# Head outputs turned back one projection later, with a denser second norm chain

### What is the reference?

```python
def mlstm_mixer(h, w_in, conv_w, conv_b, i_bias, f_bias, head_norm_w, w_out):
    proj = jnp.einsum('bsd,de->bse', h, w_in)            # q, k, v, o and the gates i, f
    qk = jax.nn.silu(causal_depthwise_conv(qk, conv_w, conv_b))
    ...
    _, hc = lax.scan(mlstm_chunk_step, init, ...)         # chunkwise matrix memory
    hs = hs * lax.rsqrt(jnp.mean(hs * hs, axis=-1, keepdims=True) + RMS_EPS)
    hs = hs.reshape(B, S, D) * head_norm_w
    gated = jax.nn.sigmoid(o_pre) * hs
    return jnp.einsum('bsd,de->bse', gated, w_out)

x = x + rmsnorm(y, mix_post_g[i])
hn = rmsnorm(x, ffn_pre_g[i])
y = sq_relu_mlp(hn, mlp_w1[i], mlp_w2[i])
x = x + rmsnorm(y, ffn_post_g[i])
```

### Which lines change?

The turn-back of head j-2 stands behind the first projection of step j (it was that of head j-1, behind the fourth), and goes to the fourth core bank instead of the first. The waits for the bank move accordingly: the numerators and the gate transposes wait for the gating, the first transposes no longer do. VectorE gates the head in step j too, and the output projections move one step on. In the second part of the norm chain of this stage two tiles stand in a slot where one stood, with fewer empty slots, and the chain starts three or four slots later.

```diff
 def heads_out(j):
-    return j // FT - 1 if j > FT and j % FT == 1 else None
+    return j // FT - 1 if j > FT and j % FT == 2 else None
...
-                "residual": {b + 8 + k: (k,) for k in range(KT)},
-                "square": {b + 9 + k: (k,) for k in range(KT)},
-                "add": {b + 10 + k: (k,) for k in range(KT)},
-                "root_pre": {b + 19: 1}, "recip_pre": {b + 20: 1},
-                "normed": {b + 21 + i: (2 * i, 2 * i + 1) for i in range(4)},
-                "high": {b + 22 + i: (2 * i, 2 * i + 1) for i in range(4)},
-                "low": {b + 23 + i: (2 * i, 2 * i + 1) for i in range(4)},
+                "residual": {b + 7 + i: (2 * i, 2 * i + 1) for i in range(4)},
+                "square": {b + 8 + i: (2 * i, 2 * i + 1) for i in range(4)},
+                "add": {b + 9 + i: (2 * i, 2 * i + 1) for i in range(4)},
+                "root_pre": {b + 14: 1}, "recip_pre": {b + 14: 1},
+                "normed": {b + 15 + i: (2 * i, 2 * i + 1) for i in range(4)},
+                "high": {b + 16 + i: (2 * i, 2 * i + 1) for i in range(4)},
+                "low": {b + 17 + i: (2 * i, 2 * i + 1) for i in range(4)},
...
-        LSTM_SLOTS = {3: lstm_slots(2), 4: lstm_slots(HEAD_BLOCKS * (HEADS + 1) + 1)}
+        LSTM_SLOTS = {3: lstm_slots(5), 4: lstm_slots(HEAD_BLOCKS * (HEADS + 2) + 1)}
...
 turn_gates(half), TensorE
                 if half:
-                    pe.wait_ge(hnorm_ready, HEADS * half)
+                    pe.wait_ge(gated_ready, HEADS * half)
 turn(j), TensorE
                 if j:
-                    pe.wait_ge(gated_ready, j)
                     pe.wait_ge(state_ready, j)
                     pe.wait_ge(hnorm_ready, j)
 numerators(j), TensorE
+                if j:
+                    pe.wait_ge(gated_ready, j)
 turn_back(j), TensorE
                 pe.wait_ge(hnorm_ready, j + 1)
-                pe.wait_ge(state_ready, j + 1)
...
-                    last = nc.tensor.transpose(core[0][:, s], hnorm[:, s], ident)
+                    last = nc.tensor.transpose(core[3][:, s], hnorm[:, s], ident)
 lstm(), TensorE
-                    for t, work in enumerate((turn, updates, numerators, turn_back)):
+                    for t, work in enumerate((turn, updates, numerators, None)):
...
                             project(("head", j, t), BLOCK["head", j, t], half)
+                        if t == 0 and j >= 2:
+                            turn_back(j - 2)
                         if t == 0 and j % HEADS == 1:
                             turn_gates(half)
-                        if j:
+                        if j and work:
                             work(j - 1)
+                turn_back(STEPS - 1)
 lstm(), VectorE
                     if j == STEPS:
+                        gate_head(j - 2)
                         probabilities(j - 1)
...
                     if j % HEADS == 1:
+                        if j > 1:
+                            gate_head(j - 2)
                         gate_columns(half)
...
                     split_lo(BLOCK["head", j, 1] + 1)
+                    if j >= 2 and j % HEADS != 1:
+                        gate_head(j - 2)
...
                     normalize(j - 1, lambda: split_lo(BLOCK["head", j, 3] + 1))
-                    gate_head(j - 1)
```

More of the change, by code:

```diff
@@ L2174, in gate_head @@
                 dve.wait_ge(evac_s["act"], EVAC[GROUPS["head", j, 3]][1])
-                steps.finish(dve.scalar_tensor_tensor(out=relu_sq[:, :], in0=core[0][:, :],
+                steps.finish(dve.scalar_tensor_tensor(out=relu_sq[:, :], in0=core[3][:, :],
                                                       scalar=vecs[:, V_HEAD_NORM + k:V_HEAD_NORM + k + 1],
```

### Where does the old version spend its time?

The page is one execution under the profiler, slowest core; times in us unless marked ns, Lnnn a source line. Parts: engine busy times, 40 slices in busy tenths (PEclk is TensorE's granted clock), DMA queues, the critical chain, the costliest instruction groups (busy, mean ns, idle before and its releaser), DMA issues.

```text
span 2092.2 us, 24656 instructions
## 1 busy us (share of the span) xinstructions
PE 1977.1 (95%) x8690; PEld 1579.2 (75%) x8690; DVE 1321.7 (63%) x2066; ACT 1058.2 (51%) x1796; POOL 87.9 (4%) x113
## 2 busy tenths in 40 slices
PE   9899999998999998899989999899999999899996
PEld 6677788886788786777777777677778888688784
DVE  2665656654766876784765866767555565577754
ACT  5454555554345436575664756634445555344431
POOL 0010000000000200110000100011000000000110
PEclk9999999999999999999999999999999999999998
DMA  4244334348533532343223342234423444833453
GB/s 155 91 148 136 136 114 166 138 160 331 172 95 92 181 116 92 97 155 91 90 70 93 121 139 93 71 99 153 166 110 121 157 165 192 337 95 93 118 173 106
DMA packets 81193, 283.95 MB, mean 136 GB/s; under 512 B 9616, under 2 KB 9744, under 8 KB 74160
## 3 DMA queue, kind: packets, MB, share of 16 engines
q1 hardware_dynamic: 60944, 228.62, 31.7%
q10 hardware_dynamic: 12448, 28.60, 4.2%
q0 software_dynamic: 7680, 25.17, 3.8%
HBM read 213.08 MB, written 69.27 MB: 135 GB/s over the span
## 4 chain that ended last, share of the span: by engine, by line
PE 74%; DVE 11%; ACT 6%; DMA 4%; issue 4%; ACTq 1%; SPq 0%; POOL 0%; DVEq 0%
PE bank L754 5%; PE bank L755 4%; PE bank L756 4%; PE bank L962 4%; PE bank L961 4%; PE bank L963 4%; PE core L911 4%; PE core L912 4%; PE core L961 4%; PE core L962 4%; PE core L913 4%; PE bank L911 4%; PE bank L912 4%; PE bank L913 4%; PE core L963 4%
## 5 line engine op out<-in xcount | busy, mean ns | idle before, releaser
L1719 DVE TENSOR_TENSOR w_lo<-raw,w_hi 128x1024 fp32r<-128x1024 f32 x148 | 184.3, 1246 | 189.6 <-ACT w_hi L1187 187.2
L1187 ACT CAST w_hi<-raw 128x1024 fp32r<-128x1024 f32 x148 | 154.7, 1047 | 189.6 <-PE core L963 56.5
L754 PE MATMUL bank<-x_hi,w_hi 128*128 128x512 f32 x560 | 229.2, 409 | 18.2 <-issue 17.2
L1364 ACT CAST h_hi<-h_raw 128x512 fp32r<-128x512 f32 x178 | 110.3, 620 | 268.4 <-PE bank L963 113.6
L756 PE MATMUL bank<-x_hi,w_lo 128*128 128x512 f32 x560 | 223.6, 399 | 0.0
L755 PE MATMUL bank<-x_lo,w_hi 128*128 128x512 f32 x560 | 223.3, 399 | 0.0
L1970 DVE TENSOR_TENSOR h_lo<-h_raw,h_hi 128x512 fp32r<-128x512 f32 x178 | 122.8, 690 | 123.5 <-ACT h_hi L1364 122.9
L961 PE MATMUL bank<-h_hi,w_hi 128*128 128x512 f32 x424 | 171.1, 403 | 15.1 <-DVE h_lo L1970 15.1
L962 PE MATMUL bank<-h_lo,w_hi 128*128 128x512 f32 x424 | 171.7, 405 | 0.0
L963 PE MATMUL bank<-h_hi,w_lo 128*128 128x512 f32 x424 | 169.3, 399 | 0.0
L961 PE MATMUL core<-h_hi,w_hi 128*128 128x512 f32 x352 | 141.8, 403 | 7.2 <-DVE y L2031 7.2
(11 more groups left out here) (294 smaller groups left out, 4447.9 us busy)
## 6 DMA issues: line engine op xcount, KB each, us to landing
raw<-weights SPq DMA_DIRECT2D x148, 512.0 KB, 3.4
h_pair_dram<-y SPq DMA_DIRECT2D x24, 1792.0 KB, 6.7
h_raw<-h_pair_dram SPq DMA_DIRECT2D x168, 256.0 KB, 2.7
w<-second_pairs SPq DMA_DIRECT2D x32, 768.0 KB, 8.0
raw_odd<-first_pairs SPq DMA_DIRECT2D x12, 1024.0 KB, 7.2
raw<-first_pairs SPq DMA_DIRECT2D x12, 1024.0 KB, 7.1
x_scratch<-y POOLq DMA_DIRECT2D x40, 256.0 KB, 2.4
xold<-x_scratch POOLq DMA_DIRECT2D x40, 256.0 KB, 3.7
```

The source lines that it names most:

```text
L754: nc.tensor.matmul(o, a, hi(t), start=(k == 0), stop=False)
L1187: nc.scalar.copy(w_hi[:, ROW[u] * T:(ROW[u] + 2) * T], raw[:, (n % RAW) * BLK:(n % RAW + 1) * BLK]).then_inc(hi_ready, 1)
L1719: dve.tensor_tensor(w_lo[:, s], raw[:, (n % RAW) * BLK:(n % RAW + 1) * BLK], w_hi[:, s].bitcast(F32), ALU.subtract).then_inc(lo_ready, 1)
```

### How fast was the old version?

| What | us |
|---|---|
| Three runs: median (lowest to highest) | 2097.82 (2092.92 to 2105.68) |
| Profiled execution: its own time; its span | 2093.98; 2092.2 |
| TensorE (PE) busy | 1977.1 (95%) |
| VectorE (DVE) busy | 1321.7 (63%) |
| ScalarE (ACT) busy | 1058.2 (51%) |

### What happened to the run time?

The kernel needs nearly the same time, 0.42% more.

The changed kernel took 2104.08 us as the median of 20 runs (2098.62 to 2120.3), the kernel before 2094.08 us in 20 runs on the same chip (2092.06 to 2109.76). The ratio is 1.0042, with a 95% interval of 1.0024 to 1.0061: slower by about 9 us. The runs of a kernel fall into two groups some 12 us apart (before: 13 of 20 from 2092.06 to 2097.82, seven from 2104.8 to 2109.76), so the ratio, which is taken over all runs, is not quite the quotient of the medians. The profiled execution took 2100.95 us, its span 2099.2; the granted clock over the span fell from 0.979 to 0.975.

A forecast was written before the change was run, and what follows sets the result against it. The prediction took TensorE to bound the mLSTM stage (busy 27.73 of 29.24 us in one step, VectorE 24.65). Its sum was 2097.8 - 21.9 + 5 + 6 = 2087 us, 8 times in 10 between 2072 and 2100.

The forecast's parts named there:

- the transposes and the gating are only moved: mLSTM stage: moving the turned-back head's transposes and VectorE's gating adds no work; no cost was put in the sum.
- the denser norm chain: mLSTM stage, two residual tiles per slot: VectorE about 30.4 us against TensorE's 27.73; costs about 3 us per half, 6 us.
- The wait of the gate transposes: Head step 9: gate transposes share the fourth core bank, so wait for the head's gating behind the convolution; about 5 us, once.
- The gain itself: mLSTM stage: 13 of TensorE's 14 waits for the normalized head vanish, 26.3 - 4.4 = 21.9 us, all on TensorE's path.
- the output projections: mLSTM stage: coming one step later, they touch no wait that ends last; no cost was put in the sum.
- within 1%: Whole kernel: time within 1% of before, chance 0.75; faster by over 1% had 0.18, slower by over 1% 0.07.
- The strongest way to slower: mLSTM stage: dense chain makes VectorE 10 us or more late in both halves, late splits stop TensorE; about 2103 us.

### Why was the prediction wrong?

The forecast was 2087 us, about 11 us faster than the 2097.8 it started from; measured were 2104.08 us, 0.42% slower than before. The main cause: late weight splits. VectorE makes the low part of each weight block (the split), and a projection cannot start without it. TensorE's waits ahead of projections rose from 17.2 to 32.6 us, which took most of the 21.9 us that the turning back was to bring, and TensorE ran at a lower clock on top. Two steps of the forecast are behind it.

- **The step that failed** is "the transposes and the gating are only moved", a term put at nothing. The wait for the normalized head did shrink as forecast, from 26.3 to 4.4 us. But the gating, 1.9 us of VectorE (0.75 + 0.43 + 0.69), was moved in VectorE's order of work from behind the normalization to a place between the weight splits for the third and the fourth projection. There the state updates, the convolution and the norm chain stand as well, and the split that the fourth projection needs came late: four such waits, of 2.7 to 3.05 us, add up to 11.2 us.
- **The term that was too small** is the denser norm chain, forecast at 6 us. Put alone into the kernel before it cost about 9 us, ratio 1.0045 (1.0026 to 1.0064). Its mechanism was forecast rightly, that VectorE gets more to do than TensorE's work covers: in the 40 us from 880 of the changed kernel VectorE was busy 36.7 us, TensorE 34.4. Four waits behind pairs of residual tiles add up to another 11.2 us. Moving the pairs out of the reciprocal's slot only moved the waits (ratio 1.0040, 1.0014 to 1.0066).
- **Both were shown by undoing them.** The table gives the length of the mLSTM stage in us and, behind it, the waits ahead of projections. Before it was 577.9, with 17.2.

| | Gating between the two splits, as changed | Gating ahead of the step's first convolution |
|---|---|---|
| Dense chain, as changed | 584.9; 32.6 | 574.9; 32.4 |
| Mostly single residual tiles | 581.7; 27.7 | 563.2; 20.2 |

Undoing one of the two only brings the kernel back to the time before the change, within the noise: with single tiles alone the ratio was 1.0017 (0.9994 to 1.0039), with the gating alone moved to where VectorE had waited for another engine (4.1 us in one step of the kernel with single tiles) it was 1.0004 (0.9979 to 1.0029). With both it was 0.9934 (0.9910 to 0.9958). The gating's place is the larger part, 10.0 or 18.5 us of the stage against 3.2 or 11.7 for the dense chain, but either alone eats most of the gain: in the dense chain the moved gating only shifts the waits from the fourth projection to the third. These stage lengths come from one profiled execution each, and the chain of single tiles is not that of before in all.

- **The wait of the gate transposes**, which turn the gates of the second half of the tokens, was forecast at 5 us, once, and is 5.5. It comes from the gating's place too: with the gating ahead of the convolution it is 1.0. So 4.5 us of what that place cost had been forecast, the rest not.
- **The gain itself** was somewhat less than 21.9 us. With both undone the stage was 14.7 us shorter than before: the wait for the normalized head was 20.9 us less (5.4), but 3.0 came back ahead of projections, and the output projections, of which the forecast said that they would touch no wait, waited 3.9.
- **What the sum had no term for** is the clock. The total of the stage's waits hardly changed (50.3 before, 52.5 after), while TensorE was busy 6.3 us longer with the same products, 4.7 of them in the stage. In the 10 us stretches that hold the waits of 3.85 us at 892 and 1223 us the granted clock was 0.66. The clock has two levels, 1.2 and 2.4 GHz, so 0.66 is a mean of both in that stretch. Not every such wait had this behind it: after one of 3.61 us at 1090 us in the kernel before the clock stayed at 1.00.
- The class "within 1%" did come true, but for a change the other way than forecast, which is no credit to the sum. The strongest way to slower that was named (a dense chain that makes VectorE late, late splits, 2103 us) came near the outcome, and for a good part of the reason. It left out that the gating's new place makes splits late as well.

Left open: how much the turning back would gain with exactly the chain of before. Its start one step later does not leave room for that chain, so it was not tried. Nor was the dense chain's number of tiles to a slot tried apart from its fewer empty slots.

### What carries over to other kernels?

Work that is "only moved" has a new place in an in-order queue, and must be priced there: list what stands between two results that the bottleneck needs (here two weight splits), and compare that stretch with the time the bottleneck takes from one to the next, not the engine's mean load with the step. Put movable work where the engine waits for another anyway. Where two loads fall into the same stretch, either can be enough to make it late, so that taking out one shows little of what both cost. And a wait that becomes longer can cost twice, once as a wait and once in the clock behind it.

### What did the runs show of the hardware that was not expected?

A VectorE copy of 128x16 elements takes 0.17 us, but 2.09 us at 929.62, just behind the start of GpSimd's all-reduce (changed kernel):

```profile
929.42 3.26 POOL L1154 PARTITION_ALL_REDUCE tot<-acc  x1 [13.27 <-DVEq L1785]
```

In the kernel before the like fell on a tiny operation of the normalization, which took 1.75 us at 844.28 instead of 0.16, beside an all-reduce from 843.76 on. The Trainium skill, "SBUF — State Buffer", section "Who interferes with whom", says that a VectorE instruction in a two-port mode, which copies can enter, and GpSimd contend for a shared pair of ports, and that whichever issues first gets it for the whole instruction. The trace agrees that the copy, which came second, took 1.9 us longer; it ended at 931.71, though, before the all-reduce's recorded end at 932.68, and spans on GpSimd are rough. That the ports are the cause no run here shows. As this delay lies ahead of the split for the fourth projection, it is part of the wait of 3.05 us at 935.18.

The other surprise is the start: executions of like kernels began at a clock of 1.00 or of 0.77 to 0.80 in the first 60 us, and by the first gate transposes they stood 11 us apart (814.0 and 825.2). The changes tested lie after that point.
